# Half of a shift row on VectorE, biases by one-row products, and later loads ahead of a block's first weight products

## The edit

The second piece pair is split: the first half of `shift1` (`j == 2`) is summed by VectorE in eight steps, after which TensorE makes one product with ones; the second half stays with TensorE, behind it. The bias of the four first pieces comes as a product of one row of ones with one row of `b_ada` (8 KB instead of 1 MB spread over the partitions). Only the first two constants (the identity and the ones) are loaded early. The first weight tiles are loaded behind the first pieces, the first weight rest is taken between the rows, and the later modulation steps come behind the rows. Before each tile's turning TensorE makes 6 products of the identity with ones, and 8 before the first weight product.

```diff
+        SQUARE = 2 * P
@@ loads
                 if n == 0:
+                    sp_queue.dma_start(C["all"][:, 0:SQUARE], A["consts"][:, 0:SQUARE]).then_inc(square_in, 16)
+                    sp_queue.dma_start(bias_row[0:1, :], A["b_ada"][:, 0:2 * D]).then_inc(bias_in, 16)
                     sp_queue.dma_start(norm_row[:, :], A["norm1_w"].broadcast_to([P, D])).then_inc(rows_in, 16)
-                    sp_queue.dma_start(mod1[:, :, :], A["b_ada"][:, 0:2 * D].rearrange("o (a n) -> o a n", a=2)
-                                       .broadcast_to([P, 2, D])).then_inc(rows_in, 16)
...
-            sp_queue.dma_start(C["all"], A["consts"]).then_inc(consts_in, 16)
             yield -60.0
+            sp_queue.dma_start(C["all"][:, SQUARE:], A["consts"][:, SQUARE:]).then_inc(consts_in, 16)
@@ ada_tensor
-                for k in range(KD):
...
+                if j == 2:
+                    pe.wait_ge(shift_used, KD)
+                    nc.tensor.matmul(side[0][:, :], C["ones"], ada_acc(2), start=True, stop=False)
+                else:
+                    for k in range(KD):
...
+                nc.tensor.matmul(side[j % 2][:, :], C["ones"][0:1, :], bias_row[0:1, tile_of_bias(j)], start=False, stop=True)\
+                  .then_inc(ada_done, 1)
@@ ada_vector
-                if j < 2 or j in (6, 7):
+                if j < 2:
+                    nc.vector.scalar_tensor_tensor(dst, bank, 1.0, norm_row[:, BANK * j:BANK * j + BANK], ALU.add, ALU.mult)\
+                      .then_inc(ada_out, 1)
+                elif j < 4:
+                    nc.vector.tensor_copy(dst, bank).then_inc(ada_out, 1)
+                elif j in (6, 7):
...
                 if j == 1:
+                    dve.wait_ge(c_ready, 1)
+                    for k in range(KD):
+                        if k % 4 == 0:
+                            dve.wait_ge(ada1_in[4 + k // 4], 16)
+                        part = ada_first[:, 4 + k // 4, k % 4, :]
+                        if k == 0:
+                            ins = nc.vector.tensor_scalar(ada_acc(2), part, c_col[:, 0:1], None, ALU.mult)
+                        else:
+                            dve.wait_ge(shift_used, k)
+                            ins = nc.vector.scalar_tensor_tensor(ada_acc(2), part, c_col[:, k:k + 1], ada_acc(2), ALU.mult, ALU.add)
+                        ins.then_inc(shift_used, 1)
@@ rows_tensor
-                if n == 0:
-                    pe.wait_ge(consts_in, 16)
+                if half == 0:
+                    idle_products(nc, C, all_banks[n], 6)
@@ products
                 if p == 0:
+                    pe.wait_ge(h_low, 2)
+                    idle_products(nc, C, big[0], 8)
                     pe.wait_ge(h_low, 2 * NT)
+                    pe.wait_ge(consts_in, 16)
@@ FIRST_ORDER, the beginnings
     "sync": (
-        "b a c2 a c4 b c b c b c a c5 b c3 b ...
+        "a b3 c2 a c6 b c a c5 b c3 b ...
     "tensor": (
-        "a b8 c2 a c22 a c21 e2 a c4 d ...
+        "a b8 c18 a c14 a c13 e2 a c4 d ...
     "vector": (
-        "a c a4 b2 a2 b3 a b2 a b a b2 a b2 a5 c a2 c a2 c a5 c a c a5 c a d a2 e ...
+        "a5 b10 c b2 a3 c a4 c a4 c a5 c a3 c a5 c a3 d a2 e ...
```

More of the change, by code:

```diff
@@ L527, in first_mixer @@
         norm_row = arena.at(170 * KB + 128, "norm_row", [P, D])
+        bias_row = arena.at(156 * KB + 128, "bias_row", [P, 2 * D])
         w1_at = {2: 136, 3: 144, 0: 152, 1: 160}
@@ L600, in first_mixer @@
         ada_chain, eps_ready = st.sem("ada_chain"), st.sem("eps_ready")
+        square_in, bias_in, shift_used = st.sem("square_in"), st.sem("bias_in"), st.sem("shift_used")
+        SQUARE = 2 * P
         FIRST = 32
@@ L607, in ada_acc, with tile_of_bias @@
             return (acc_first if j < 4 + FIRST // 8 else acc_last)[:, j % 2, :]
+        def tile_of_bias(j):
+            return slice(COLS[j], COLS[j] + BANK)
         def mod_row(j):
@@ L657, in ada_tensor @@
                     pe.wait_ge(ada_out, j - 1)
-                for k in range(KD):
[L659 to L663, removed]
+                if j == 2:
[4 more added lines that the diff above has]
+                        if k % 4 == 0:
+                            pe.wait_ge(ada1_in[2 * j + k // 4], 16)
+                        nc.tensor.matmul(side[j % 2][:, :], c_col[:, k:k + 1].broadcast_to([P, P]),
+                                         ada_first[:, 2 * j + k // 4, k % 4, :], start=(k == 0), stop=False)
+                if j == 0:
+                    pe.wait_ge(square_in, 16)
+                    pe.wait_ge(bias_in, 16)
+                nc.tensor.matmul(side[j % 2][:, :], C["ones"][0:1, :], bias_row[0:1, tile_of_bias(j)], start=False, stop=True)\
+                  .then_inc(ada_done, 1)
             for j in range(4, N_ADA):
@@ L680, in ada_vector @@
                     yield -190.0
-                    dve.wait_ge(rows_in, 32)
+                    if j == 0:
+                        dve.wait_ge(rows_in, 16)
                 else:
@@ L4205 @@
     "sync": (
-        "b a c2 a c4 b c b c b c a c5 b c3 b c5 b c3 b c2 b c3 b c3 b c3 b c b3 c b4 c b2 c b c b3 c b c b2 c3 b "
+        "a b3 c2 a c6 b c a c5 b c3 b c5 b c3 b c2 b c3 b c3 b c3 b c b3 c b4 c b2 c b c b3 c b c b2 c3 b "
         "c2 a c4 b c2 b2 c2 b c b c7 b c b3 "),
     "tensor": (
[1 row of a table removed]
[1 row of a table added]
         "c19 d2 c8 d2 c16 d c7 d c3 d c8 d c4 a c7 d2 c6 d2 c2 g f c7 g f c g c f c f g c2 f c f c f g c g c g f "
```

## The program it belongs to

```python
mod = jax.nn.silu(c) @ w_ada + b_ada                      # (1, 6 * 1024)
shift1, scale1, gate1, shift2, scale2, gate2 = [m[:, None, :] for m in jnp.split(mod, 6, axis=-1)]
h = rms_norm(x, norm1_w) * (1.0 + scale1) + shift1
proj = h @ w_in                                           # attention, indexer and convolution inputs
...
x = x + gate1 * (y_mix @ w_out)
h2 = rms_norm(x, norm2_w) * (1.0 + scale2) + shift2
x = x + gate2 * peer_ffn(h2, peer_wq, peer_subkeys, peer_u, peer_v)
```

## Baseline

| what | before |
|---|---|
| time, median of 3 runs | 3365.44 us (3362.11 to 3369.93) |
| the profiled execution: time, span | 3367.17 us, 3365.4 us |
| TensorE products busy, share of the span | 3012.6 us, 90% |
| VectorE busy | 2430.1 us, 72% |
| ScalarE busy | 1392.1 us, 41% |
| mean load and store rate | 269 GB/s |
| mean granted TensorE clock | 0.96 |
| the loads of the first four pieces: each, median from issue to landing | 1024 KB, 18.0 us |
| the load of all constants: size, from issue to landing | 1914.5 KB, 26.4 us |

### Its profile

The page is one execution under the profiler, slowest core; times in us unless marked ns, Lnnn a source line. Parts: engine busy times, 40 slices in busy tenths (PEclk is TensorE's granted clock), DMA queues, the critical chain, the costliest instruction groups (busy, mean ns, idle before and its releaser), DMA issues. The chain is left out here.

```text
span 3365.4 us, 35225 instructions
## 1 busy us (share of the span) xinstructions
PE 3012.6 (90%) x11968; PEld 1988.2 (59%) x11968; DVE 2430.1 (72%) x4830; ACT 1392.1 (41%) x2332; POOL 713.0 (21%) x583
## 2 busy tenths in 40 slices
PE   7999988887788777777789999999899999969999
PEld 4676633333333333333357898777788888857777
DVE  4888678777777777777759765555789888964665
ACT  2344222222222222222234333444588888853764
POOL 0000144444444444444410000000121222100000
PEclk9998989999988999999899999999999999989999
DMA  7423499999999999999962111343899999931112
GB/s 295 138 76 101 178 374 415 417 408 420 418 407 421 421 408 417 417 419 409 418 256 82 59 56 45 101 170 108 322 363 375 373 369 375 371 125 63 57 45 76
DMA packets 163767, 905.93 MB, mean 269 GB/s; under 512 B 27137, under 2 KB 27649, under 8 KB 71810
## 3 DMA queue, kind: packets, MB, share of 16 engines
q0 software_dynamic: 84000, 549.52, 39.8%
q1 hardware_dynamic: 79586, 354.11, 28.8%
HBM read 896.71 MB, written 31.99 MB: 276 GB/s over the span
## 5 line engine op out<-in xcount | busy, mean ns | idle before, releaser
L256 PE MATMUL peer_acc<-peer_uv,peer_diag 128*128 128x512 f32 x1952 | 959.3, 643 | 257.0 <-ACT peer_diag L308 254.6
L256 PEld LDWEIGHTS peer_acc<-peer_uv,peer_diag 128*128 128x128 f32 x1952 | 389.4, 205 | 806.2 <-issue 459.6
L435 DVE CUSTOM_DVE_ANT_0 peer_uv<-peer_uv,firsts_h 128x1024 f32<-128x1024 f32 x512 | 626.8, 1226 | 321.0 <-DMA peer_uv<-in_peer_uv,peer_experts 319.6
L213 POOL DMA_INDIRECT peer_uv<-in_peer_uv,peer_experts x512 | 590.2, 1153 | 1117.3 <-PE peer_acc L256 684.6
L3146 DVE TENSOR_TENSOR slotted_low<-slotted_raw,slotted_high 128x2048 fp32r<-128x2048 f32 x192 | 434.2, 2288 | 64.3 <-ACT slotted_high L3091 64.1
L3091 ACT ACTIVATE slotted_high<-slotted_raw 128x2048 fp32r<-128x2048 f32 x192 | 365.7, 1920 | 58.4 <-PE slotted_h L3044 47.8
L308 ACT ACTIVATE peer_diag<-all_consts,peer_weights 128x128 f32<-128x128 f32 x512 | 165.1, 390 | 313.6 <-DVE peer_weights L416 305.6
L299 ACT ACTIVATE peer_act_in<-peer_act_in 128x4 f32<-128x4 f32 (+2 forms) x131 | 26.8, 205 | 628.5 <-DVE peer_act_in L435 628.5
L3044 PE MATMUL slotted_h<-slotted_high,slotted_xT_high 128*128 128x512 f32 x512 | 203.1, 397 | 0.6 <-DVE slotted_xT_low L3153 0.6
L3044 PE MATMUL slotted_h<-slotted_high,slotted_xT_low 128*128 128x512 f32 x512 | 200.2, 391 | 0.0
L3044 PE MATMUL slotted_h<-slotted_low,slotted_xT_high 128*128 128x512 f32 x512 | 199.6, 390 | 0.0
(11 more groups left out here) (786 smaller groups left out, 5694.2 us busy)
## 6 DMA issues: line engine op xcount, KB each, us to landing
slotted_raw<-in_moe_w SPq DMA_DIRECT2D x192, 1024.0 KB, 7.3
mixers_raw<-in_w_in SPq DMA_DIRECT2D x56, 512.0 KB, 3.3
firsts_ada_raw<-in_w_ada_later SPq DMA_DIRECT2D x64, 256.0 KB, 2.7
third_raw<-in_w_in SPq DMA_DIRECT2D x30, 512.0 KB, 3.3
firsts_raw<-in_w_in SPq DMA_DIRECT2D x28, 512.0 KB, 3.5
firsts_ada_first<-in_w_ada_first SPq DMA_DIRECT2D x8, 1024.0 KB, 18.0
peer_uv<-in_peer_uv,peer_experts POOLq DMA_INDIRECT x512, 11.3
ffn_w_raw<-in_peer_wq SPq DMA_DIRECT2D x10, 512.0 KB, 8.4
```

The costliest lines, as they stand in the source:

```text
L213: pool.indirect_dma_start(uv[:, n % R, :, :].rearrange("p a d -> p (a d)"), None, A["peer_uv"], bass.IndirectOffsetOnAxis(ap=experts[:, si ...
L256: mm = nc.tensor.matmul(acc[t % 2][j][:, :], diag[:, n % 4, :], uv[:, n % R, 1, j * BANK:(j + 1) * BANK], start=(n == first), stop=(m == E ...
L435: nc.vector.tensor_tensor_reduce(uv[:, n % R, 0, :], uv[:, n % R, 0, :], h2[:, t, :], 1.0, 0.0, ALU.mult, ALU.add, act_in[:, side, i:i + 1 ...
```

## On the chip

Change in run time: +0.38%.

The changed kernel took 3375.82 us (median of 11; 3370.84 to 3380.21), the kernel before 3362.11 us (median of 11). The ratio is 1.0038, with a 95% interval of 1.0029 to 1.0048: slower by 13.7 us at the medians. The runs of one kernel lie up to 13 us apart (3357.19 to 3369.93 for the kernel before), so the difference rests on the medians and not on single runs.

A forecast was written before the change was run, and what follows sets the result against it. TensorE was taken to set the end; its pause, the shorter rows and the faster first tile came out even. Adding 5 us of waits for modulation steps to 3365.4 gave 3370 us, range 3360 to 3379.

The forecast's parts named there:

- no clear change: Whole kernel: time within 0.2% of the kernel before, chance 0.46.
- slower by over 0.2%: Whole kernel: time more than 0.2% above the kernel before, chance 0.38.
- The pause of TensorE while VectorE sums the shift half: Behind the second scale half: TensorE idles 7 us, from near 26 to the sum at 33.
- a clock that falls: After TensorE's idle 7 us: eleven products cost nearer 13 us with a slow start, 9.5 at full clock.
- The last shift row: Before the first weight product: the last modulation row comes at 46 instead of 41.0.
- the first weight product: Start of block one's weight products: near 58.5, 3 us late, but at full clock.
- The first tile: First weight products: at full clock, 0.23 us each, as products with ones fill the waits; wins back 3 us.
- The waits for the late steps: Behind the first weight product: TensorE waits for modulation steps, up to 8 us, taken as 5.
- the forecast end of 101: Modulation steps behind the rows: the 24th ends near 59 + 22 x 1.9 = 101, against 92.1 before.
- forecast to want it near 92: TensorE's new order: it wants the 24th step after 45 parts of 0.7 us, near 92.
- ten steps were said to run between the rows before: Between the modulation rows of the kernel before: ten modulation steps ran there; now they start behind the rows.
- what the rows and the first tile win back: Rows behind the last shift row take 12 us for 14; the first tile's full clock wins back 3 us.

## Review

### Why the prediction came out as it did

The measured outcome: 13.7 us slower at the medians (3362.11 to 3375.82 us, ratio 1.0038). The main cause is the later modulation steps. They were moved behind the rows, so that only one of them is done when the first weight product starts (six were in the kernel before). TensorE, which works in a fixed order, still asks for the 16th step after 32 weight parts and for the 24th after 45 (a part is three products, 0.7 us). The loads of the steps have two buffers and brought one every 1.92 us, so TensorE waited. With nothing changed but four buffers for these loads the kernel took 3365.4 us, about 10 us less; the turning of the index weights, a product of TensorE that was 13.65 us late in the changed kernel, was then 2.4 us late. With the steps put back in their old places alone it took 3369.8 us, and that turning came 8.3 us earlier than in the changed kernel.

The forecast was 3370 us, slower by 5, with a range of 3360 to 3379 that holds the measured time; the largest chance, 0.46, was on no clear change, and 0.38 on slower by over 0.2%, which came. The way and the place were right and the size was not: 5 us against 13.7. The forecast time missed by only 6 us because it was counted from 3365.4 us, the median of three runs of the kernel before, which was 3 us above that of eleven. Step by step:

- The pause of TensorE while VectorE sums the shift half was forecast at 7 us with a clock that falls: it was 6.85 us, the window from 26 to 41 us was granted 0.66, and the one-row product after it took 2.07 us instead of 1.12. The Trainium skill says in "TensorE: Matmul & The Clock Gate", Part 1, that the low clock is the default and that activity releases it; the trace agrees, 1.12 us again from 45 us on. The last shift row was forecast at 46 and came at 46.4; the first weight product at 58.5 and came at 58.7.
- The first tile was to win back the 3 us by which the first weight product is later, because its products run at full clock: right. After 18 weight parts and one product with ones the changed kernel stood at 71.40 + 1.02 = 72.4 us; the kernel before stood at 76.42 - 6 x 0.69 = 72.3 there (it began its second product with ones at 76.42, after 24 parts; a part is three products of 0.23 us).
- The waits for the late steps, "could reach 8 us; I take 5, as loads may come faster": the mechanism was right, and this term was mis-sized. The loads came no faster. The first step began at 57.9 and the 24th ended at 104.1, 1.92 us each, nearly the 1.9 that was read from before; the forecast end of 101 was already too early, and cutting the waits from 8 to 5 had no row behind it. TensorE began the product that needs the 24th step at 104.2, where it was forecast to want it near 92. That its waits for the steps alone came to 4.15 + 1.16 = 5.31 us, close to the 5, is luck: the larger one is for the 16th step, which the forecast did not look at. The Trainium skill puts a load at about 2 us plus its bytes at 436 GB/s, most of the 2 us until the landing is confirmed ("DMA: Bandwidth & Descriptors", Anatomy of one DMA, stated there for loads that GpSimd issues); by that estimate 256 KB take 2.6 us, and in this trace they took 2.5 us at the least and 2.8 in the median from issue to landing. With two buffers a step can then come about every (2.8 + 0.75) / 2 = 1.8 us, an estimate from the rows of this trace, 0.75 us being the step itself; with four, rows of four steps took 3.3 us.
- Left out of the sum: what hangs on the late steps. TensorE waited 9.05 us in all. Besides the 5.31 it waited 1.21 us for a weight rest that VectorE takes between the steps, and 2.53 us for a bank that ScalarE had not emptied, because ScalarE waited 10.8 us for a weight tile whose load stood in the queue behind those of the steps. And the clock fell: after the 4.15 us wait, and again at 104.2, a product with ones took 2.05 us instead of 1.02, and from 80 to 110 us the granted clock was 0.83. Of the 13.5 us that were lost after the 18th part, the waits leave 13.5 - 9.05 = about 4.5, and the low clock is what the trace shows there.
- A misread number: ten steps were said to run between the rows before. There were six.
- The pause was weighed against what the rows and the first tile win back, and left out as even. Against the kernel before that holds, but without the pause the gain would have stayed: with the shift half back on TensorE alone the changed kernel took 3372.2 us, 3.6 us less, and the turning of the index weights came 4.5 us earlier. So the pause is the second cause, a quarter to a third of the loss. What it costs hangs on the rest: with four buffers, and the pause still there, that turning came at 98.65 us, about 1 us later than with the shift half and the steps both undone (97.53).

Not tested by itself: what the later loads of constants and weights are worth. With the shift half and the steps both undone the kernel was still 0.10% slower than before (interval 0.01 to 0.19), and in its trace the first weight product starts 2.3 us after the last row was ready, behind the filling products.

### What to carry to other kernels

When work is moved out of a gap to shorten a row of dependent operations, count what its loads need: a chain with two buffers has a pace of its own, here about half of load time plus step, whatever engine time is free later, and a consumer in a fixed order must not ask for it sooner than that pace. Filling products seem to need an early start: in the changed kernel, with six of them ahead of each turning, TensorE was granted 1.00 from 41 to 55 us, against 0.78 before; behind a wait of 2.56 us, with the shift half and the steps undone, sixteen filling instructions took 3.78 us, and the first weight product behind them still took 0.77 us instead of 0.48. An engine's sum that feeds a waiting engine could stand behind the work that doesn't need it: here the second shift half stood behind the pause, and its loads had landed by about 30.7 us (the last was issued at 8.1, and the longest took 22.6). No run tried that order.

### What the runs showed of the hardware

A pause doesn't set the speed of what follows by its length alone. With four buffers, after pauses of 0.73 and 1.51 us, a product with ones took 1.10 us, nearly its 1.02 without a pause. After two pauses of the same 2.56 us, sixteen filling instructions took 2.67 us in one kernel (the steps put back) and 3.78 us in another (the shift half put back as well), against 2.05 us behind a pause of 0.73 in the changed kernel. And there, after 1.16 us, but 2.4 us behind another pause of 2.53, the product with ones took the full 2.05 us; the window from 101.8 to 107 us was granted 0.50.
